# Second layer of a two-layer encoder: the own queries' scores gather the tokens of all keys, and the value weights are applied last

### What is the reference?

```python
def _trunk(x, ...):                       # x: 512 or 256 tokens x 1024
    # layer 0: mLSTM mixer and SwiGLU; layer 1: GLA mixer and SwiGLU
    for i in range(2):
        h = _rmsnorm(x, norm_mix_g[i])
        x = x + (_mlstm_mixer, _gla_mixer)[i](h, ...)
        h = _rmsnorm(x, norm_ffn_g[i])
        x = x + _swiglu(h, ffn_w_gu[i], ffn_w_down[i])
    return _rmsnorm(x, norm_final_g)

def _gla_mixer(h, w_in, w_a2, b_a, head_g, w_out):       # 4 heads, dk 128, dv 256
    q, k, v, r, a_f, a_b = jnp.split(h @ w_in, [...], axis=-1)
    q = _heads(q) * dk ** -0.5
    lg_f = log_sigmoid(a_f @ w_a2[0] + b_a[0]) / 16
    lg_b = log_sigmoid(a_b @ w_a2[1] + b_a[1]) / 16
    # S_t = diag(exp(lg_t)) S_{t-1} + k_t v_t^T,  o_t = q_t S_t, in both directions
    o = _gla_scan(q, k, v, lg_f) + _flip(_gla_scan(*flipped, lg_b))
    return (_merge_heads(_rmsnorm(o, head_g)) * silu(r)) @ w_out
```

### What does the change do?

The values of all tokens are no longer computed. By the own scores A of a head, the output is (A x) Wv instead of A (x Wv): the tokens x are turned to token-major form during the last down projection of layer 0 (`turn_x`), the scores of all keys against the 128 own queries are made (`own_scores`, `all_scores`), they gather the tokens of two heads at a time (`gathered`, 16 pieces of 256 columns), and the value weights are applied to what was gathered (`heads_output`). The square of the norm's factor goes into the keys, the gain of the norm into the gathered pieces. The gates come before the keys, the logits and the soft-plus in two pairs of heads, the queries between the two halves of the keys, and the slots of weights stand in that order. Tiles, banks and rings are laid out anew (ten raw buffers instead of nine from slot 63 on).

```diff
-S_K1, S_GATE1, S_Q1, S_V1, S_R1, S_OUT1, S_FFN1 = (51, 53), 52, 54, 56, 60, 64, 68
+S_GATE1, S_K1, S_Q1, S_V1, S_R1, S_OUT1, S_FFN1 = 51, (52, 55), 53, 56, 60, 64, 68
+AT_V1, AT_R1 = (56, 60), (58, 62)
...
-NSIX, NDEEP = 6, 9
+NSIX, NDEEP = 6, 10
...
-W_AT = places(((0, 2), (S_WIDE, 3)))
+W_AT = places(((0, (0, 1)), (S_Q1, (2, 1, 0)), (AT_V1[0], (3, 1, 0))))
...
+            def turn_x(c):
+                pe.wait_ge(x_added, 2 * KC + c + 1)
+                if c >= 2:
+                    pe.wait_ge(x_lo_ready, c - 1)
+                    pe.wait_ge(x_picked, c - 1)
+                for t in range(TT):
+                    last = nc.tensor.transpose(bank[c % 2][:, t * P:(t + 1) * P], xT[:, c, t * P:(t + 1) * P], ident[:, :])
...
-            by_feature(S_K1[0], [4, 5], h_of[2], 2 * KC)
-            norm_sum(2, 2, 1)
...
             for k in range(KC):
+                pe.wait_ge(h_lo_ready, 2 * KC + k + 1)
                 mm(bank[3][:, :], both[:, k, :], hB_hi[:, k, :], k == 0, False)
                 last = mm(bank[3][:, :], both[:, k, :], hB_lo[:, k, :], False, k == KC - 1)
+                if k == KC - 2:
+                    turn_x(KC - 2)
...
+            turn_x(KC - 1)
+            norm_sum(2, 2, 6)
...
-            by_feature(S_K1[1], [6, 7], h_of[2], middle=logits)
+            by_feature(S_K1[0], [4, 5], h_of[2], between={2: [do(logits, 0)]})
...
-            pe.wait_ge(k_taken, 3)
+            pe.wait_ge(z_taken, 2)
             for half in range(2):
                 by_token(S_Q1 + half, half, [(6, own)], (own_hi, own_lo))
...
-            def state(h):
...
-                mm(bank[2][:, 0:DV], kt[:, 0, :], v_tok[:, 0, vs], True, True)
-                for t in range(1, TT):
-                    last = mm(bank[2][:, DV:2 * DV], kt[:, t, :], v_tok[:, t, vs], t == 1, t == TT - 1)
...
-            def own_output(h):
...
-            for i in range(4):
...
-                by_token(S_V1 + i, half, [(4 * cb + t, ts) for t, ts in enumerate(tiles)],
-                         h_of[2], between, v1_tile)
...
+            def all_scores(h):
...
+                for t in range(TT):
+                    out = bank[(0, 7)[h % 2]][:, t * P:(t + 1) * P]
+                    last = mm(out, kd[h][:, t, :], qe[h][:, min(t, 1), :], True, t >= 2)
+                    if t < 2:
+                        last = mm(out, picks[:, t, :], a_sb[:, h % 2, 0, :], False, True)
+                last.then_inc(at_mm, 1)
+
+            def gathered(pair, c):
+                m = KC * pair + c
+                if c == 0:
+                    pe.wait_ge(at_lo_ready, 2 * pair + 2)
+                if c >= 3:
+                    pe.wait_ge(g_lo_ready, m - 2)
+                out = bank[G_BANKS[pair][c % 3]][:, 0:2 * P].rearrange("p (h n) -> p h n", h=2)
+                hi, lo = at_hi_lo[pair]
+                for t in range(TT):
+                    last = three(out, (x_hi[:, c, t, :], x_lo[:, c, t, :]), (hi[:, t, :, :], lo[:, t, :, :]),
+                                 t == 0, t == TT - 1)
+                last.then_inc(g_mm, 1)
+
+            def heads_output(pair, half):
...
+                    for k in range(4):
...
+                        last = three(bank[O_BANKS[2 * pair + i]][:, 0:DV], (g_hi[:, kk, qs], g_lo[:, kk, qs]),
+                                     (hi[:, k, vs], lo[:, k, vs]), kk == 0, kk == KC - 1)
...
+            logits(1)
+            turn_queries()
+            pe.wait_ge(k_taken, 2)
+            by_feature(S_K1[1], [4, 5], h_of[2],
+                       between={2: [do(own_scores, 0), do(own_scores, 1)], 5: [do(all_scores, 0), do(all_scores, 1)]})
+            for c in range(KC):
+                gathered(0, c)
+                if c == 3:
+                    own_scores(2)
+                    own_scores(3)
+            all_scores(2)
+            all_scores(3)
+            heads_output(0, 0)
+            heads_output(0, 1)
+            pe.wait_ge(k_taken, NH)
+            r_gate(0)
+            for c in range(KC):
+                gathered(1, c)
+            heads_output(1, 0)
+            heads_output(1, 1)
             turn_own(0, 0, y_tok)
-            own_output(3)
+            r_gate(1)
```

More of the change, by code:

```diff
@@ L69, in places @@
     for n in range(NSLOT):
-        start, many = next(r for r in reversed(rings) if n >= r[0])
-        i = (n - start) % many
+        start, ring = next(r for r in reversed(rings) if n >= r[0])
+        i = ring[(n - start) % len(ring)]
         uses[i] = uses.get(i, 0) + 1
@@ L149, in build @@
         with ExitStack() as r:
-            x_own, v_own, r_own = [sb(n, [P, D], F32, r) for n in ("x_own", "v_own", "r_own")]
-            k_own, q_own = sb("k_own", [P, NH, P], F32, r), sb("q_own", [P, NH, P], F32, r)
+            x_lo = sb("x_lo", [P, KC, TT, P], F32R, r)
+        with ExitStack() as r:
+            raw_6_7 = [sb(f"raw{i}", [P, SLOT], F32, r) for i in (6, 7)]
         xT = sb("xT", [P, KC, T])
@@ L171, in build @@
         with ExitStack() as r:
-            w_hi.append(sb("w_hi2", [P, SLOT], F32R, r))
-            w_lo.append(sb("w_lo2", [P, SLOT], F32R, r))
+            w_hi_3, w_lo_3 = sb("w_hi3", [P, SLOT], F32R, r), sb("w_lo3", [P, SLOT], F32R, r)
+            with ExitStack() as r2:
+                at_hi_lo = [[sb(f"at_{part}{i}", [P, TT, 2, P], F32R, r2) for part in ("hi", "lo")] for i in range(2)]
             y_tok, gained = sb("y_tok", [P, D], F32, r), sb("gained", [P, KC, P], F32, r)
@@ L195, in build @@
             a_lo = sb("a_lo", [P, FB, T], F32R, r)
+        lg, own_lg = sb("lg", [P, NH, 256 + T]), sb("own_lg", [P, 2, 2, P])
         with ExitStack() as r:
[L197 to L200, removed]
+            w_hi.append(sb("w_hi2", [P, SLOT], F32R, r))
         with ExitStack() as r:
             g_final = sb("g_final", [P, D], F32, r)
[L203 to L207, removed]
+        g_hi = sb("g_hi", [P, KC, 2 * P], F32R)
+        with ExitStack() as r:
+            raw_8_9 = [sb(f"raw{i}", [P, SLOT], F32, r) for i in (8, 9)]
+        x_hi = sb("x_hi", [P, KC, TT, P], F32R)
         piv = sb("piv", [P, NH, 2, 2])
-        piv_exp = sb("piv_exp", [P, NH, 2])
         rstd_col = sb("rstd_col", [P, 2, TT])
         own_col = sb("own_col", [P, 2])
-        raw += [sb(f"raw{i}", [P, SLOT]) for i in range(NRAW, NSIX)] + raw_deep
+        raw += [sb(f"raw{i}", [P, SLOT]) for i in range(NRAW, NSIX)] + raw_6_7 + raw_8_9
+        with ExitStack() as r:
+            w_lo.append(sb("w_lo2", [P, SLOT], F32R, r))
+        g_lo = sb("g_lo", [P, KC, 2 * P], F32R)
+        rows_g = sb("rows_g", [P, T])
+        picks = sb("picks", [P, 2, P])
+        w_hi.append(w_hi_3)
+        w_lo.append(w_lo_3)
+        a_sb = sq_sum[:, :].rearrange("p (h d n) -> p h d n", h=2, d=2)
+        cum = sq[:, 1, :].rearrange("p (h d n) -> p h d n", h=2, d=2)
+        q_own, k_own = [ht[:, i, :].rearrange("p (h n) -> p h n", h=NH) for i in range(2)]
+        kd = [lg[:, h, 0:T].rearrange("p (t n) -> p t n", t=TT) for h in range(NH)]
+        qe = [lg[:, h, T:].rearrange("p (d n) -> p d n", d=2) for h in range(NH)]
         dn_out = silu_0
@@ L310, in _ @@
                 sp.dma_start(xT[:, 2 * i:2 * i + 2, :], x_in[:, 2 * i:2 * i + 2, :]).then_inc(x_back[i], 16)
-            for n in range(S_OUT + 2, S_GATE1 + 1):
+            for n in range(S_OUT + 2, S_K1[0] + NSIX):
                 if n == S_SIX + NSIX - 1:
@@ L316, in _ @@
             sp.dma_start(w_a2[:, :, :], a2_in).then_inc(a2_loaded, 16)
-            for n in range(S_GATE1 + 1, NSLOT):
+            for n in range(S_K1[0] + NSIX, NSLOT):
                 if n == S_DEEP + NSIX:
[L319 to L322, removed]
+                    sp.wait_ge(g_mm, 2 * KC)
                 if n == S_FFN1 + 6:
@@ L358, in by_feature @@
                                      k == 0, k == KC - 1)
-                    if k == at and middle is not None:
-                        middle()
+                    if k in between:
+                        for todo in between[k]:
+                            todo()
                 last.then_inc(slot_done, 1)
@@ L539, in _ @@
                         last.then_inc(dn_done, 1)
-            by_feature(S_K1[0], [4, 5], h_of[2], 2 * KC)
-            norm_sum(2, 2, 1)
+                    if b and 0 < m < KC - 1 and k == 7:
+                        turn_x(m - 1)
             pe.wait_ge(w_lo_ready, S_GATE1 + 1)
@@ L619, in do @@
-            def do(what, h):
-                return lambda: what(h)
-            for i in range(4):
-                cb, half = i // 2, i % 2
-                if i == 0:
-                    pe.wait_ge(z_taken, NH)
[L626 to L629, removed]
-                           [(), (do(state, 1),), (do(own_output, 1), do(keys_and_scores, 2))])[i]
-                by_token(S_V1 + i, half, [(4 * cb + t, ts) for t, ts in enumerate(tiles)],
-                         h_of[2], between, v1_tile)
@@ L634, in turn_x @@
-            def turn_x():
-                pe.wait_ge(xo_ready, 1)
```

(279 more changed lines are left out.)

280 lines of the change are left out of this document (111 added, 169 removed).

### What did one profiled run look like?

How to read it: one execution, slowest core, us unless ns; L and a number is a source line. 1 busy time by engine, 2 the same in 40 slices (tenths; PEclk the granted TensorE clock), 3 DMA queues, 4 the chain that set the end, 5 groups by cost and what they waited for, 6 DMA issues and landing times.

```text
span 853.1 us, 9397 instructions; the slowest of 8 cores (850.3 to 853.1 us)
## 1 busy us (share of the span) xinstructions
PE 832.0 (98%) x3752; PEld 676.5 (79%) x3752; DVE 467.3 (55%) x625; ACT 373.3 (44%) x494; POOL 118.1 (14%) x129
## 2 busy tenths in 40 slices
PE   8899999999999999999999999999998999899996
PEld 7688878888787888888888888888886888778885
DVE  3773358886563332343332333344458964788985
ACT  4532357776434222231112222233246445787775
POOL 2201044433220011110000111111100010100001
PEclk9999999999999999999999999999999999999998
DMA  7424220004822222223222222210076412899991
GB/s 224 171 88 136 79 81 14 37 1 143 300 101 98 99 99 99 75 71 126 100 99 97 100 80 79 69 69 1 1 230 237 149 57 96 258 333 343 344 342 53
DMA packets 17899, 110.47 MB, mean 129 GB/s; under 512 B 2112, under 2 KB 2624, under 8 KB 5696
## 3 DMA queue, kind: packets, MB, share of 16 engines
q1 hardware_dynamic: 17856, 109.87, 37.7%
HBM read 109.34 MB, written 0.52 MB: 129 GB/s over the span
## 4 chain that ended last, share of the span: by engine, by line
PE 94%; DVE 2%; DMA 2%; ACT 1%; SPq 1%; issue 1%; POOL 0%; ACTq 0%; DVEq 0%
PE bank L335 92%; DMA xT<-in_x 2%; DVE w_lo L1158 1%; SPq L299 0%; PE bank L478 0%; POOL own_lo L1608 0%; PE bank L692 0%; DVE ht L1131 0%; DVE w_lo L1118 0%; ACT w_hi L728 0%; PE bank L590 0%; ACT w_hi L775 0%; PE bank L657 0%; DVE x_own L1557 0%; DVE sq_sum L1125 0%
## 5 line engine op out<-in xcount | busy, mean ns | idle before, releaser
L1118 DVE TENSOR_TENSOR w_lo<-raw,w_hi 128x2048 fp32r<-128x2048 f32 (+1 forms) x98 | 221.7, 2266 | 160.2 <-ACT w_hi L728 159.3
L728 ACT CAST w_hi<-raw 128x2048 fp32r<-128x2048 f32 (+1 forms) x99 | 185.2, 1872 | 110.3 <-PE bank L335 110.2
L335 PE MATMUL bank<-hB_hi,w_hi 128*128 128x512 f32 x392 | 155.3, 396 | 0.0
L335 PE MATMUL bank<-hB_lo,w_hi 128*128 128x512 f32 x392 | 154.7, 395 | 0.0
L335 PE MATMUL bank<-hB_hi,w_lo 128*128 128x512 f32 x384 | 151.5, 395 | 0.0
L919 ACT ACTIVATE silu<-silu 128x512 f32<-128x512 f32 x22 | 13.9, 633 | 171.8 <-DVE silu L1340 171.8
L335 PEld LDWEIGHTS bank<-hB_hi,w_hi 128*128 128x128 f32 x392 | 73.8, 188 | 17.5 <-issue 0.2
L335 PEld LDWEIGHTS bank<-hB_lo,w_hi 128*128 128x128 f32 x392 | 73.8, 188 | 17.3 <-issue 0.2
L335 PEld LDWEIGHTS bank<-hB_hi,w_lo 128*128 128x128 f32 x384 | 72.3, 188 | 16.9
L335 PE MATMUL bank<-hA_hi,w_hi 128*128 128x512 f32 x200 | 80.6, 403 | 5.2 <-DVE w_lo L1158 2.2
L335 PE MATMUL bank<-hA_hi,w_lo 128*128 128x512 f32 x200 | 79.5, 397 | 0.0
(11 more groups left out here) (226 smaller groups left out, 1274.9 us busy)
## 6 DMA issues: line engine op xcount, KB each, us to landing
raw<-in_w SPq DMA_DIRECT2D x95, 1024.0 KB, 6.9
xT<-in_x SPq DMA_DIRECT2D x7, 512.0 KB, 8.8
raw<-in_w SPq DMA_DIRECT2D x6, 256.0 KB, 12.7
raw<-in_w_gate SPq DMA_DIRECT2D x2, 512.0 KB, 8.0
raw<-in_w SPq DMA_DIRECT2D x2, 512.0 KB, 3.5
raw<-in_w SPq DMA_DIRECT2D x4, 128.0 KB, 5.1
xT<-in_x SPq DMA_DIRECT2D x2, 256.0 KB, 4.4
w_a<-in_a SPq DMA_DIRECT2D x1, 512.0 KB, 5.4
```

Source lines behind the costliest of these rows:

```text
L335: return nc.tensor.matmul(out, lhsT, rhs, start=start, stop=stop)
L728: S.copy(w_hi[at][:, 0:w], raw[i][:, 0:w]).then_inc(w_hi_ready, 1)
L1118: V.tensor_tensor(w_lo[at][:, 0:w], raw[i][:, 0:w], w_hi[at][:, 0:w].bitcast(F32), ALU.subtract).then_inc(w_lo_ready, 1)
```

### What were the times without the change?

| what | value |
|---|---|
| time, median of 3 | 855.4 us (855.38 to 855.85) |
| the profiled execution's own time | 854.94 us |
| its span, slowest core | 853.1 us (cores: 850.3 to 853.1 us) |
| TensorE matmul busy | 832.0 us, 98% |
| VectorE, ScalarE, GpSimd busy | 467.3 us, 373.3 us, 118.1 us |
| 640 to 680 us: TensorE, VectorE, ScalarE busy | 37.8, 34.8, 23.9 us |
| chain that ended last | PE 94%, DVE 2%, DMA 2% |
| granted TensorE clock, mean | 0.995 on the slowest core |
| HBM read | 109.34 MB |

### Did it help?

Change in run time: -1.6%.

| | before | after |
|---|---|---|
| median | 855.62 us (855.38 to 855.96, 4 runs) | 842.15 us (841.50 to 843.13, 4 runs) |
| span of the profiled execution, slowest core | 853.1 us | 840.6 us (the execution took 842.66 us) |
| TensorE busy | 832.0 us, 98% | 816.1 us, 97% |

The ratio of after to before is 0.9843, with a 95% interval of 0.9826 to 0.986: 13.5 us or 1.6% less.

What follows compares the result with a forecast made beforehand. The prediction took TensorE, busy 98% of the span, to bound the kernel where the change acts. 855.4 us less 16.7 us of work plus 7 us of new idle time gave about 846 us, predicted as 846.0 us, between 840.0 and 854.0.

Steps and rivals of the forecast that it cites:

- TensorE bounds the stretch: Where the change acts, TensorE is busy 98% of the span, so its streamed columns and any new wait emptying it count.
- The sum of the work, 16.7 us less: TensorE's work around layer 1's mixer: 59.1 us leave, 42.4 us come, so it falls by 16.7 us.
- The 288 matmuls 256 wide: Added products, 192 gathering tokens by the scores and 96 applying value weights: 0.12 us each, 34.6 us.
- the score products: Added scores: 24 float32 products 128 wide at 0.185 us each, 4.4 us.
- The 32 token transposes: Added transposes of the tokens: 3.4 us at 0.11 us each.
- About 7 us of new idle time: Own queries, second half of keys, scores and gathering wait for VectorE, ScalarE or GpSimd: about 7 us given back.
- The value projection hid the chain of gates: In the old order, 45 us of value projection depended on nothing and covered the gate chain, which the change uncovers.
- The weight transfers should not hold: Feed-forward behind the mixer keeps its products; its weight transfers start relatively earlier, so should not hold it; no size given.

### Why was the prediction right in outcome and where its terms were off?

**The time.** Forecast were 846.0 us, with a range of 840.0 to 854.0 us; measured were 842.15 us. The direction and the mechanism were right, the gain of 13.5 us was put at 9.6 us.

**TensorE bounds the stretch: right, and shown.** The main cause of the gain is that TensorE streams fewer columns. The value projection of all 512 tokens, 192 matmuls of 512 columns at 0.23 us, is replaced by 288 matmuls of 256 columns at 0.12 us, and the per-head states, outputs and key transposes by 5.2 us of score products. The mixer of layer 1 fell from 132.4 to 114.9 us and the feed-forward of layer 0 ahead of it rose by 3.3 us, both as means of eight cores. Doing the gathering of one pair of heads twice brought the kernel to 852.8 us, 10.7 us more, where the added matmuls amount to 11.5 us, so this work is paid for nearly in full.

**The sum of the work, 16.7 us less: nearly right.** The 288 matmuls 256 wide took 35.0 us (forecast 34.6) and the score products 5.2 us (4.4: the 0.185 us of each was read from a group of two, and in groups of twelve each took 0.216 us). The 32 token transposes stood at 3.4 us in the forecast (32 at its 0.11 us are 3.5). They took about 4.1 us: 3.3 us more in the feed-forward of layer 0, of which 0.7 us is a wait of one of the six groups for the residual that VectorE adds, and 0.8 us for two groups behind it. With waits taken out, the work of the mixer fell by 18.5 us on core 4 (from 132.4 less 6.4 of waits to 114.6 less 7.1), which less the 2.6 us of transposes in the feed-forward of layer 0 is 15.9 us.

**"About 7 us of new idle time": this step failed.** TensorE's waits in the mixer went from 6.4 to 7.1 us on core 4, and 0.7 us came in the down projection of layer 0, so 1.4 us was new. The forecast named the right places (own queries, second half of the keys, gathering), but the waits there came to 1.8, 0.8 and 1.0 us, about half of its 7 us, and it did not subtract 3.3 us of waits that the old order had at the queries, the values and the output of the last head. This term was 5.6 us too large. The saving in work, put 0.8 us too high, and 0.7 us more each at the start and in the last feed-forward took 2.2 us of that back, which leaves 3.4 of the 3.9 us between forecast and measurement. The forecast had no term for the clock: on four of the eight cores it fell behind the wait of 1.8 us, the 24 products of the queries took 7.2 us instead of 5.65 us, and the mixer took 0.5 us longer.

**"The value projection hid the chain of gates": right, and it is why the new order is a part of the gain.** In the old order, removing 14.9 us of value products (a third of them, the low part of the weights) brought only 4.6 us (850.7 us), and removing 29.9 us only 9.7 us (845.6 us); TensorE then waited 4.9 us and 5.8 us for ScalarE's values ahead of the first scores, and 2.0 us and 7.9 us for weights that VectorE splits within the chain. The first scores stood as good as still: the 8.4 and 16.8 us that were removed ahead of them moved them by 0.14 and 0.16 us. In the changed kernel the logits, soft-plus, log gates and sums go in two pairs of heads, with the second behind the start of the second half of the keys. Put back into one block ahead of those keys, with every matmul kept, they cost 9.0 us: the wait for the keys grew from 0.8 to 7.8 us, one of 3.2 us came ahead of it, and the clock fell. So the new arithmetic without the split keeps about 4.2 us of the gain (851.1 us against 855.3 us). What the new order would bring with the old arithmetic was not measured.

**"The weight transfers should not hold" the last feed-forward: right.** It took 94.7 us before and 95.3 us after in the mean; its HBM traffic stays near 340 GB/s in both. On four of the eight cores after the change its start fell into a low clock (0.75 from 735 to 740 us on core 0), and it took 95.9 or 96.0 us there instead of 94.7 or 94.8 us. In the profile of before no core did so. In the profiles of the two kernels in the old order with fewer value products it is six cores and one, with the gates in one block one, so these single executions do not show whether it is due to the change.

What stays open: the 0.7 us more ahead of layer 0's feed-forward is within the spread from core to core (246.7 to 250.6 us before) and was not looked into. Ten raw buffers instead of nine were not tried alone; the last feed-forward, which they serve, became no faster.

### What carries over to other kernels?

When only a few rows of a product are wanted, ask which operand can be contracted last: applying the scores to the tokens first and the weights afterwards turned 192 matmuls of 512 columns into 288 of 256. Before counting such a saving, look at which chain of VectorE and ScalarE work the removed matmuls had covered and how much slack there is at the point where TensorE meets it (here about 0.15 us): beyond that slack, work saved ahead of that point brings nothing until the chain is cut into parts and the first part is used while the second is still being made. Read the slack from everything that TensorE waits for there: here the queries and keys were ready 3 us ahead of it, but the values that ScalarE takes only 0.3 us. And price the new waits against those that the old order had at the same places, each read from the trace.

### What did the runs show of the hardware?

An idle stretch of TensorE cost more than its length. With the gates in one block, behind waits of 3.2 and 7.8 us, the granted clock stood at 0.50, the level of 1.2 GHz, and 512-column matmuls followed each other every 0.43 us instead of every 0.23 us; 2.2 us were lost before it was back. A shorter wait can do it too. Behind the changed kernel's wait of 1.8 us ahead of the own queries, the same on all eight cores, the clock stayed at 1.00 on four of them and fell to 0.50 on the other four 0.8 to 1.5 us after TensorE had gone on, so that 24 products took 7.2 us instead of 5.65 us. Behind the waits of 0.8 and 1.0 us it stayed at 1.00 on every core that had them. The Trainium skill, "TensorE: Matmul & The Clock Gate", section "What's actually happening", names two levels, 1.2 GHz when idle and 2.4 GHz when busy; the steps of 0.43 and 0.23 us in this trace agree with that.
